# The second product of the first FFN, one level of a seven-product block scheme

## The chip, the cores and the metric

The kernel runs on all 8 NeuronCores of one Trainium2 chip. Each core computes its own 128 of the 1024 output rows, and, because attention and the Fourier mix need the other tokens, the whole first FFN for all 1280 tokens (1024 latent, 256 context). No data goes between cores. The metric is the device time of the slowest core in microseconds, the median over runs.

## The reference, cut to what matters

```python
def swiglu(h, w_in, w_out):
    hu = h @ w_in                       # (1280 tokens, 1024) @ (1024, 2 * 2816)
    a, u = hu[..., :D_FF], hu[..., D_FF:]
    return (jax.nn.silu(a) * u) @ w_out # (1280, 2816) @ (2816, 1024)

def macaron_ffn(x, mod, base, g, w_in, w_out):
    h = adaln_norm(x, g, mod, base)
    return x + 0.5 * mod_vec(mod, base + 2) * swiglu(h, w_in, w_out)

x   = macaron_ffn(x,   mod_lat, 0, g_ffn1, w_ffn1_in, w_ffn1_out)   # 1024 tokens
ctx = macaron_ffn(ctx, mod_ctx, 0, g_ffn1, w_ffn1_in, w_ffn1_out)   # 256 tokens
h_lat, h_ctx = adaln_norm(x, g_mix, mod_lat, 3), adaln_norm(ctx, g_mix, mod_ctx, 3)
q, k, v, u, ga, gf = split_projection(h_lat @ w_in)                 # u feeds Re(2-D DFT)
```

The change is in `(silu(a) * u) @ w_out` of the first FFN, called FFN1 here. After it come the mixers, a second FFN and the final norm.

## The kernel before

Every float32 product is made of three float32r matmuls (`three`, lines 631 to 633): an operand is split into a high part (ScalarE copy to float32r) and a low part (VectorE subtraction), and high x high, low x high and high x low are added in PSUM.

**Phase 1** is FFN1's first product. It runs over 22 groups of 128 columns of a or u (`OPS`, line 54; eight operations a group), already as a scheme of seven latent products over halves of tokens and of depth, beside the context tokens. GpSimd forms the sums of weight blocks (`sums_of`, line 2009), ScalarE and VectorE split them into `w_high` and `w_low` six operations ahead (`SLOTS`), TensorE multiplies, and the gated values of a pair of groups land in `a11, a12, a21, a22` (128 x 512) and `aX` and are stored by SyncE to `g_scr`. SyncE's queue also brings the next weights and the adaLN weights that VectorE uses up between its splits (`late_item`).

**Phase 2** is FFN1's second product, 66 steps of `products(n)`. A step loads one 128 x 1024 block of `w_ffn1_out` into `w2raw` (three buffers) and 128 FF rows of gated values into `graw` (two buffers), splits both (`products_high` on ScalarE, `products_low` on VectorE, three buffers each), and multiplies them for 4, 4 and 2 tiles of 128 tokens in three rounds of 22 steps: 24, 24 and 12 matmuls of 512 columns a step. After a round VectorE multiplies PSUM by the gate (`gated_out`), GpSimd adds the residual (`residual`), ScalarE and VectorE form norms, and in the third round TensorE also turns the near tokens (`near_turn`, line 850) and makes the position DFT of the 8 latent tiles (`tile_dft`, 24 matmuls of 256 columns each; seven of them between products and the eighth behind the last).

**Behind it** come the Q strips (`rows_times` over 8 weight strips, 6 matmuls each), `context_turn`, the U strips and the K/V strips. All engines work through a fixed program order and wait on semaphores; DMAs go through SyncE's queue in order.

The lines that give the pace of phase 2:

```python
def product_load(n): ...  sp.wait_ge(pr_lo, 2 * (n - 3) + 1)   # low part of the weights of step n - 3
def gated_load(n): ...    sp.wait_ge(pr_lo, 2 * (n - 2) + 2)   # low part of the values of step n - 2
def products_high(n): ... act.wait_ge(*step_used(n - 3))       # TensorE is through with step n - 3
```

## Time and profile before

| what | value |
|---|---|
| median of 3 runs | 1299.2 us (1297.96 to 1300.54) |
| the profiled execution, slowest core's device time | 1298.97 us |
| its span in the trace (core 4) | 1296.9 us; the eight cores 1288.4 to 1296.9 us |
| TensorE busy | 1228.6 us, 95% of the span |
| VectorE, ScalarE, GpSimd busy | 792.0, 512.4, 177.3 us |
| mean granted TensorE clock | 0.969 on core 4, 0.969 to 0.984 over the cores |

Device time and span differ by about 2 us, which lie outside the first and last instruction. Matmuls overlap in the pipeline, so the busy time of one (some 395 ns for 512 columns) is about 1.7 times the distance between the starts of two; costs are counted in starts.

### The profile page before, as it was taken

What the parts mean: (1) busy time and instruction counts of PE and PEld (TensorE: products, weight loads), DVE (VectorE), ACT (ScalarE), POOL (GpSimd) and SP (SyncE); (2) the same over time, 40 slices, a digit from 0 to 9 for tenths busy, and PEclk for the clock granted to TensorE, in tenths of its full rate; (3) what the DMA queues carried; (4) which work ended last, traced back from release to release, by engine and by line L of the source; (5) the groups of instructions that cost most, each with busy time, mean ns of one, the idle gap of its engine ahead of it and who ended that gap; (6) DMA issues with size and microseconds to landing.
All of it is one profiled execution on the core that took longest, in us unless ns stands there. A gap on an engine that the chain in (4) does not pass through costs nothing.

```text
span 1296.9 us, 16298 instructions; the slowest of 8 cores (1288.4 to 1296.9 us)
## 1 busy us (share of the span) xinstructions
PE 1228.6 (95%) x6218; PEld 1022.6 (79%) x6218; DVE 792.0 (61%) x1090; ACT 512.4 (40%) x754; POOL 177.3 (14%) x113
## 2 busy tenths in 40 slices
PE   5799999999999999999899999999998989978997
PEld 3287888888888888888788888888887977866886
DVE  4677666655665666656534343435657657788776
ACT  7462222322222223222233223323545445666664
POOL 0123113211311132113000011001401100000000
PEclk9999999999999999999999999999999998998887
DMA  9712243233332454544385436434845623498994
GB/s 286 233 34 80 91 128 109 89 114 103 117 107 89 140 161 133 160 130 139 122 246 178 146 124 212 149 141 148 238 152 176 188 83 100 137 283 278 275 320 146
DMA packets 117553, 203.79 MB, mean 157 GB/s; under 512 B 8548, under 2 KB 54884, under 8 KB 117476
## 3 DMA queue, kind: packets, MB, share of 16 engines
q1 hardware_dynamic: 117280, 202.68, 50.7%
q8 instruction: 49, 0.80, 0.3%
q14 instruction: 28, 0.23, 0.1%
q10 hardware_dynamic: 164, 0.06, 0.0%
q0 software_dynamic: 32, 0.02, 0.0%
HBM read 187.76 MB, written 14.97 MB: 156 GB/s over the span
## 4 chain that ended last, share of the span: by engine, by line
PE 79%; DVE 8%; DMA 6%; ACT 3%; issue 2%; SPq 2%; POOL 1%; DVEq 0%; ACTq 0%
PE ps L631 25%; PE ps L633 24%; PE ps L632 24%; DMA strip<-in_w_ffn_out_dram 4%; DVE slo L1787 2%; PE ps L762 1%; DMA ada<-in_w_ada_dram 1%; PE ps L981 1%; SPq L474 1%; ACT shi L1318 1%; PE ps L640 1%; DMA strip<-in_w_attn_branch_dram 0%; SPq L468 0%; PE ps L850 0%; PE ps L970 0%
## 5 line engine op out<-in xcount | busy, mean ns | idle before, releaser
L1129 ACT ACTIVATE w_high<-raw 128x512 fp32r<-128x512 f32 x172 | 107.8, 629 | 307.1 <-PE ps L633 198.1
L1489 DVE TENSOR_TENSOR w_low<-raw,w_high 128x512 fp32r<-128x512 f32 x172 | 134.5, 785 | 129.9 <-ACT w_high L1129 128.0
L1518 DVE TENSOR_TENSOR W2L<-w2raw,W2H 128x1024 fp32r<-128x1024 f32 x66 | 86.7, 1314 | 178.5 <-ACT W2H L1259 178.4
L631 PE MATMUL ps<-W2H,gH 128*128 128x512 f32 x440 | 174.5, 397 | 3.3 <-DVE gL L1518 3.3
L632 PE MATMUL ps<-W2L,gH 128*128 128x512 f32 x440 | 174.0, 395 | 0.0
L633 PE MATMUL ps<-W2H,gL 128*128 128x512 f32 x440 | 173.9, 395 | 0.0
L1787 DVE TENSOR_TENSOR slo<-strip,shi 128x1024 fp32r<-128x1024 f32 x118 | 145.0, 1258 | 29.2 <-ACT shi L1318 28.3
L1259 ACT ACTIVATE W2H<-w2raw 128x1024 fp32r<-128x1024 f32 x66 | 70.0, 1061 | 207.3 <-PE ps L633 199.2
L1318 ACT ACTIVATE shi<-strip 128x1024 fp32r<-128x1024 f32 x118 | 122.5, 1056 | 57.8 <-PE ps L633 30.4
L631 PEld LDWEIGHTS ps<-W2H,gH 128*128 128x128 f32 x440 | 83.4, 189 | 22.6 <-DVE gL L1518 3.8
L631 PE MATMUL ps<-Ch,w_high 128*128 128x256 f32 x352 | 99.3, 282 | 0.6 <-DVE w_low L1489 0.6
L633 PE MATMUL ps<-Ch,w_low 128*128 128x256 f32 x352 | 99.4, 282 | 0.0
L632 PE MATMUL ps<-Cl,w_high 128*128 128x256 f32 x352 | 99.2, 282 | 0.0
L633 PEld LDWEIGHTS ps<-W2H,gL 128*128 128x128 f32 x440 | 83.2, 189 | 19.3
L2013 POOL TENSOR_TENSOR raw<-raw 128x512 f32<-128x512 f32 x21 | 37.4, 1781 | 446.3 <-DVE w_low L1489 446.3
L632 PEld LDWEIGHTS ps<-W2L,gH 128*128 128x128 f32 x440 | 83.3, 189 | 18.8
L2007 POOL TENSOR_TENSOR raw<-raw 128x512 f32<-128x512 f32 x63 | 92.0, 1460 | 4.9
L1689 DVE SCALAR_TENSOR_TENSOR late_acc<-late_w,cond,late_acc 128x512 f32<-128x512 f32 x98 | 73.0, 744 | 0.0
L631 PEld LDWEIGHTS ps<-Ch,w_high 128*128 128x128 f32 x352 | 67.0, 190 | 3.8 <-DVE w_low L1489 1.1
L632 PEld LDWEIGHTS ps<-Cl,w_high 128*128 128x128 f32 x352 | 67.0, 190 | 2.7
L2040 POOL TENSOR_TENSOR acc<-acc,Hf 128x1024 f32<-128x1024 f32 x10 | 25.5, 2566 | 311.6 <-DVE acc L1524 283.4
L633 PEld LDWEIGHTS ps<-Ch,w_low 128*128 128x128 f32 x352 | 67.0, 190 | 0.0
(330 smaller groups left out, 2675.2 us busy)
## 6 DMA issues: line engine op xcount, KB each, us to landing
w2raw<-in_w_ffn_out_dram SPq DMA_DIRECT2D x66, 512.0 KB, 3.8
late_w<-in_w_ada_dram SPq DMA_DIRECT2D x112, 256.0 KB, 2.9
raw<-in_w_ffn_in_dram SPq DMA_DIRECT2D x22, 1024.0 KB, 5.7
strip<-in_w_ffn_in_dram SPq DMA_DIRECT2D x44, 512.0 KB, 12.3
strip<-in_w_in_dram SPq DMA_DIRECT2D x32, 512.0 KB, 4.8
g_scr<-a SPq DMA_DIRECT2D x44, 256.0 KB, 2.1
graw<-g_scr SPq DMA_DIRECT2D x44, 256.0 KB, 2.7
strip<-in_w_ffn_out_dram SPq DMA_DIRECT2D x22, 512.0 KB, 13.5
```

Of the source, the lines that this page charges most:

```text
L631: pe.matmul(out, lh, rh, start=start, stop=False, skip_group_check=shared)
L632: pe.matmul(out, lh, rl, start=False, stop=False, skip_group_check=shared)
L633: return pe.matmul(out, ll, rh, start=False, stop=stop, skip_group_check=shared)
L1129: act.activation(w_high[j % SLOTS][:, :, :], block_of(op, g), ACT.Copy).then_inc(w_hi, 1)
L1259: act.activation(W2H[n % 3][:, :], w2raw[n % 3][:, :], ACT.Copy).then_inc(pr_hi, 1)
L1318: act.activation(shi[split_of(p)[0]][:, :], strip[slot][:, :], ACT.Copy).then_inc(strip_hi, 1)
L1489: dve.tensor_tensor(w_low[j % SLOTS][:, :, :], block_of(*OPS[j]), w_high[j % SLOTS][:, :, :].bitcast(F32), ALU.subtract).then_inc(w_lo, 1)
L1518: return dve.tensor_tensor(dst, a, b, ALU.subtract)
L1689: dve.scalar_tensor_tensor(dst[:, :], late_w[n % 3][:, :], cond[:, k, s:s + 1], dst[:, :], ALU.mult, ALU.add).then_inc(done, 1)
L1787: dve.tensor_tensor(slo[split_of(p)[0]][:, :], strip[raw_of(p)[0]][:, :], shi[split_of(p)[0]][:, :].bitcast(F32), ALU.subtract).then_inc(s ...
L2007: return pool.tensor_tensor(dst, a, b, ALU.subtract)
L2013: pool.tensor_tensor(s1, s3, s1, ALU.add).then_inc(w_sum, 1)
```

## The change

FFN1's second product becomes one level of a scheme of seven block products. Tokens are cut in two halves of five tiles (`HALF_TILES`: four latent and one context each), FF into even and odd 128-row blocks (11 pairs), columns into two halves of 512. Seven products of 11 steps each (77 steps) multiply 5 token tiles by 128 FF rows by 512 columns: 15 matmuls of 512 columns a step. In phase 1 GpSimd forms four sums of gated values per pair for the latent and four for the context tokens (in place, behind the stores of the raw ones), and SyncE stores all seven blocks. In phase 2 GpSimd forms the sums of weight blocks for five of the seven products. VectorE (ScalarE for the first product) takes the partial sums out of PSUM between products. The first two steps are split while phase 1's last operations run. The position DFT moves from between the products to between the Q strips.

```diff
-NSTEP = 3 * NF
-TILES = [0, 1, 2, 3, 6, 7, 4, 5, 8, 9]
+NPROD = 7
+NSTEP = NPROD * NPAIR
+HALF_TILES = ((0, 1, 2, 3, 8), (4, 5, 6, 7, 9))
+W2_SUMMED = (0, 2, 3, 4, 5)
+SUM_BANKS = 2 * ((0, 2, 4, 7, 1),) + 3 * ((3, 6, 5, 0, 2),) + 2 * ((4, 7, 1, 3, 6),)
+OPENS = (0, 2, 5)
+NEAR_AFTER = (71, 72, 73, 75)
+ADDED_AT = {26 + j: j for j in range(NQ)}
+ADDED_AT.update({60 + j: NQ + j for j in range(NQ)})
...
@@ sync
                 if second and i < NPAIR - 1:
+                    if op == "S2":
+                        context_raw(i)
+                    if op == "S3":
+                        context_sums(i)
...
+                    if op == "A12":
+                        sums_first(i - 1)
+                    if op == "A22":
+                        sums_second(i - 1)
...
             def product_load(n):
...
+                    sp.wait_ge(pr_lo, 2 * (n - 3) + 1)
+                    if n - 3 < NPAIR:
+                        sp.wait_ge(w_sum, w2_summed(n - 3))
...
+                sp.dma_start(w2raw[n % 3][:, 0:D if x == 0 else NT], T["w_ffn1_out"][f * P:(f + 1) * P, w]).then_inc(w2_in[n % 3], 16)
...
@@ tensor
+                for q in range(NQ):
+                    if i == 0:
...
+                            pe.wait_ge(half_out, OUT_FROM + NQ * (x - 2) + q + 1)
+                    w = slice(q * P, (q + 1) * P)
+                    mm = three(ps[:, SUM_BANKS[x][q], :], gH[s][:, w], gL[s][:, w], W2H[s][:, :], W2L[s][:, :], i == 0 and x in OPENS, last, True)
...
+            pe.wait_ge(half_out, OUT_FROM + 5 * NQ + 1)
+            pe.wait_ge(near_set, KD)
             for k in range(KD):
                 if k % 2 == 0:
                     pe.wait_ge(near_lo, k // 2 + 1)
                 rows_times(ST_Q + k, 4, Hh[:, k, OWN], Hl[:, k, OWN], k == 0, k == KD - 1)
+                if k >= 1:
+                    tile_dft(k - 1)
+            tile_dft(NB - 1)
...
@@ scalar
+                if x in W2_SUMMED[1:]:
+                    act.wait_ge(w_sum, w2_summed(n))
+                else:
+                    act.wait_ge(w2_in[n % 3], 16 * (n // 3 + 2))
...
             for j in range(8, NOP):
+                if j == OP["S3", NGRP - 1]:
+                    products_high(0)
+                    products_high(1)
...
@@ vector
+            def sums_out(x):
+                for q in range(NQ):
+                    t2, t1 = HALF_TILES[0][q], HALF_TILES[1][q]
+                    product = ps[:, SUM_BANKS[x][q], :]
+                    dve.wait_ge(tile_done, NQ * x + q + 1)
...
+                    elif x == 3:
+                        mv = plus(acc[:, t2, D1], product, acc[:, t2, D0])
...
+            def gated_out(x, qs):
+                for q in qs:
...
+                    times(acc[:, t, h], acc[:, t, h], gate_of(q)[:, h]).then_inc(x_gated, 1)
...
+            for n in range(2, NSTEP):
+                x, i = divmod(n - 2, NPAIR)
+                if i == 0 and x >= 2:
+                    sums_out(x - 1)
                 products_low(n)
+                if x in (5, 6) and i < 2:
+                    gated_out(x - 1, ((0, 1, 2), (3, 4))[i])
...
@@ gpsimd
+            def latent_sums(i):
+                pool.wait_ge(g11, i + 1)
+                pool.wait_ge(g21, i + 1)
+                pool.wait_ge(st21, 32 * i + 16)
+                pool.tensor_tensor(a21[:, :], a21[:, :], a11[:, :], ALU.add).then_inc(s_sum, 1)
...
+            def w2_sums(n):
...
+                else:
+                    less(loaded, loaded, kept).then_inc(w_sum, 1)
+
+            for i in range(NPAIR):
+                sums_of(2 * i + 1)
+                context_sums(i)
+                if i < NPAIR - 1:
+                    sums_of(2 * i + 2)
+                    latent_sums(i)
...
+            for n in range(2 * NPAIR, 6 * NPAIR):
+                if n in ADDED_AT:
+                    residual(ADDED_AT[n])
+                w2_sums(n)
```

## Rows read from the trace of the kernel before

**Rows 1.** The page, part 1: busy time, share of the span, instructions.

```profile
PE 1228.6 (95%) x6218; PEld 1022.6 (79%) x6218; DVE 792.0 (61%) x1090; ACT 512.4 (40%) x754; POOL 177.3 (14%) x113
```

**Rows 2.** Stages by time: length, busy (instructions) per engine, clock, DMA share, GB/s.

```profile
130.00:639.00 509.00, 509.00 (x2734) 437.30 (x2733) 316.20 (x488) 130.42 (x221) 112.55 (x76) 1.00 0.41 121
...
648.00:893.00 245.00, 245.00 (x1055) 198.77 (x1054) 95.95 (x113) 80.07 (x106) 10.80 (x5) 0.99 0.53 168
893.00:984.00 91.00, 89.09 (x485) 76.78 (x484) 54.67 (x66) 44.58 (x67) 17.38 (x9) 0.98 0.61 186
984.00:1003.00 19.00, 14.52 (x72) 11.50 (x71) 18.86 (x20) 14.61 (x18) 5.70 (x2) 1.00 0.57 177
1003.00:1019.00 16.00, 15.40 (x130) 15.10 (x129) 15.13 (x19) 9.03 (x14) 5.24 (x4) 1.00 0.57 185
```

**Rows 3.** TensorE in order of time around phase 2's start: start, duration, idle before.

```profile
641.21 0.47 PE L631 MATMUL ps<-B22H,w_high 128*128 128x512 f32 x1 [1.49 <-DVE uT L1521]
...
647.56 0.50 PE L631 MATMUL ps<-W2H,gH 128*128 128x512 f32 x1 [3.32 <-DVE gL L1518]
...
651.23 0.48 PE L631 MATMUL ps<-W2H,gH 128*128 128x512 f32 x1
```

**Rows 4.** Groups of instructions by line, shapes apart: count, busy us, mean ns, idle before.

```profile
L1518 DVE TENSOR_TENSOR W2L<-w2raw,W2H 128x1024 fp32r<-128x1024 f32 x66 | 86.7, 1314 | 178.5 <-ACT W2H L1259 178.4
...
L1518 DVE TENSOR_TENSOR gL<-graw,gH 128x512 fp32r<-128x512 f32 x44 | 30.1, 684 | 0.3 <-ACT gH L1263 0.3
...
L1259 ACT ACTIVATE W2H<-w2raw 128x1024 fp32r<-128x1024 f32 x66 | 70.0, 1061 | 207.3 <-PE ps L633 199.2 <-DMA w2raw<-in_w_ffn_out_dram 8.1
...
L1263 ACT ACTIVATE gH<-graw 128x512 fp32r<-128x512 f32 x44 | 27.1, 616 | 0.9 <-DMA graw<-g_scr 0.9
...
L2007 POOL TENSOR_TENSOR raw<-raw 128x512 f32<-128x512 f32 x63 | 92.0, 1460 | 4.9
...
L2040 POOL TENSOR_TENSOR acc<-acc,Hf 128x1024 f32<-128x1024 f32 x10 | 25.5, 2566 | 311.6 <-DVE acc L1524 283.4 <-DMA Hf<-in_x_dram 28.2
...
L1524 DVE TENSOR_TENSOR acc<-ps,bc_gate 128x512 f32<-128x512 f32 x20 | 12.3, 683 | 6.0 <-PE ps L633 5.9
...
L1755 DVE SCALAR_TENSOR_TENSOR Hl<-acc,tok_rinv,Hh 128x1024 fp32r<-128x1024 f32 x8 | 10.2, 1279 | 0.0
```

**Rows 5.** VectorE in order of time, around GpSimd's first two residuals.

```profile
769.51 4.27 DVE L1524 TENSOR_TENSOR acc<-ps,bc_gate 128x512 f32<-128x512 f32 x7
773.70 2.45 DVE L1518 TENSOR_TENSOR W2L<-w2raw,W2H 128x1024 fp32r<-128x1024 f32 x1
...
778.22 1.23 DVE L1518 TENSOR_TENSOR W2L<-w2raw,W2H 128x1024 fp32r<-128x1024 f32 x1 [1.47 <-ACT W2H L1259]
```

**Rows 6.** GpSimd in order of time, the same stretch.

```profile
770.29 4.78 POOL L2040 TENSOR_TENSOR acc<-acc,Hf 128x1024 f32<-128x1024 f32 x2 [129.28 <-DVE acc L1524]
```

**Rows 7.** DMA issues of the whole run: count, KB each, median us to landing.

```profile
w2raw<-in_w_ffn_out_dram SPq DMA_DIRECT2D x66, 512.0 KB, 3.8
...
g_scr<-a SPq DMA_DIRECT2D x44, 256.0 KB, 2.1
graw<-g_scr SPq DMA_DIRECT2D x44, 256.0 KB, 2.7
```

**Rows 8.** Waits in phase 1 (200 to 640 us): total us, times, longest.

```profile
POOL raw L2013 <- DVE w_low L1489: 318.7, 16, 21.1
...
ACT w_high L1129 <- POOL raw L2007: 87.7, 16, 5.7
```

**Rows 9.** TensorE's waits from 640 to 1060 us: total us, times, longest.

```profile
PE ps L631 <- DVE slo L1787: 7.7, 5, 2.7
...
PE ps L850 <- DVE near_t L1763: 1.9, 1, 1.9
```

**Rows 10.** TensorE in order of time: first and last of one DFT tile's 24 matmuls.

```profile
983.79 0.28 PE L631 MATMUL ps<-Hh 128*128 128x256 f32 x1
...
986.54 0.28 PE L633 MATMUL ps<-Hh,Hl 128*128 128x256 f32 x1
```

More of the change, by code:

```diff
@@ L817, in products @@
             def products(n):
-                r, f = n // NF, n % NF
+                x, i = divmod(n, NPAIR)
                 pe.wait_ge(pr_lo, 2 * n + 2)
-                s = n % 3
-                for t in TILES[0:4] if r == 0 else TILES[8:10] if r == 2 else TILES[4:8] if f == NF - 1 else range(4, 8):
-                    bank = bank_of(t)
-                    if f == 0 and r == 0:
-                        for free in (((silu11, NPAIR), (g11, NPAIR), (vec_copied, 1)), ((c21_set, NGRP),), ((c12_set, NGRP),), ((u3_set, NGRP), (gX, NPAIR)))[t]:
-                            pe.wait_ge(*free)
-                    if f == 0 and r == 1:
-                        pe.wait_ge(x_gated, 2 * (t - 4) + 2)
-                    if f == 0 and r == 2:
-                        pe.wait_ge(x_gated, 12)
-                    w = slice((t % 4) * P, (t % 4 + 1) * P)
-                    for half in range(2):
-                        h = half_of_d(half)
-                        mm = three(ps[:, bank + half, :], gH[s][:, w], gL[s][:, w], W2H[s][:, h], W2L[s][:, h], f == 0, f == NF - 1)
-                    if f == NF - 1:
+                s, last = n % 3, i == NPAIR - 1
@@ L836, in products @@
                         mm.then_inc(tile_done, 1)
-                if f < NF - 1:
+                if not last:
                     mm.then_inc(w2_used, 1)
@@ L2029, in _, with context_sums @@
             less(s4, a12_0, s2).then_inc(w_sum, 1)
-            for g in range(1, NGRP):
-                sums_of(g)
+            def context_sums(i):
+                b0, b1, b2, b3 = (aX[:, b * P:(b + 1) * P] for b in range(4))
+                pool.wait_ge(gX, i + 1)
+                pool.wait_ge(stX, 32 * i + 16)
+                pool.tensor_tensor(b2, b0, b2, ALU.add).then_inc(s_sum, 1)
+                pool.wait_ge(s_sum, 8 * i + 1)
+                less(b0, b1, b0).then_inc(s_sum, 1)
+                pool.wait_ge(s_sum, 8 * i + 2)
+                less(b1, b2, b1).then_inc(s_sum, 1)
+                pool.wait_ge(s_sum, 8 * i + 3)
+                less(b3, b3, b1).then_inc(s_sum, 1)
+                pool.wait_ge(s_sum, 8 * i + 4)
@@ L2033, in _ @@
+            for i in range(NPAIR):
[4 more added lines that the diff above has]
+                    latent_sums(i)
+            for n in range(3):
+                w2_sums(n)
             pool.wait_ge(vec_copied, 1)
             pool.dma_start(vec_scr, vec_row[:, :]).then_inc(vec_saved, 16)
[L2036 to L2040 removed]
@@ L2042, in _, with residual @@
-            for pos in range(NB):
-                residual(pos)
+            latent_sums(NPAIR - 1)
+            for n in range(3, NPAIR):
+                w2_sums(n)
+            def residual(j):
+                t, d = PIECES[j]
+                h = half_of_d(d)
+                pool.wait_ge(*((half_out, OUT_FROM + j + 1) if j < NQ else (x_gated, j - NQ + 1)))
+                pool.wait_ge(*piece_landed(j))
+                pool.tensor_tensor(by_chunk(acc[:, t, h]), by_chunk(acc[:, t, h]), x_piece(j), ALU.add).then_inc(x1_set, 1)
@@ L2044, in _ @@
+            for n in range(2 * NPAIR, 6 * NPAIR):
+                if n in ADDED_AT:
+                    residual(ADDED_AT[n])
+                w2_sums(n)
+            for j in range(2 * NQ, 3 * NQ):
+                residual(j)
             for r in range(4):
@@ L2047, in _ @@
                                    ALU.subtract).then_inc(near_lo, 1)
-            for pos in range(NB, NKT):
-                residual(pos)
+            for j in range(3 * NQ, NPIECE):
+                residual(j)
             for d in range(4):
```

421 lines of the change are left out of this document (255 added, 166 removed).

## Prediction

> **What bounds the kernel now.** I read the busy times first: TensorE is busy 95% of the span, no other engine above 61% [rows 1]. Then the stages by time: in phase 1 and in the first two rounds of phase 2 TensorE has no idle time at all (509.00 of 509.00 us, 245.00 of 245.00), and the other engines have at most 62% there [rows 2]. So both are bound by the number of matmul columns, and a matmul removed is worth the distance of two starts. For that distance I take the first two rounds: 1055 matmuls in 245 us, of which some 1.4 us are a slow start (below), so 243.6 / 1055 = 0.231 us for 512 columns at the 2.4 GHz level (granted clock 0.99) [rows 2]. Third I looked for what TensorE waits for around phase 2: 1.49 us before phase 1's last operation, 3.32 us before the first product [rows 3], 1.9 us for the shifted near tokens and 7.7 us for the low parts of strips [rows 9]. Behind the 3.32 us the first ten matmuls start 3.67 us apart from first to tenth, where nine distances would be 2.08 us: that wait also cost 1.6 us at the 1.2 GHz level [rows 3].
>
> **Products.** Before: 44 steps of 24 matmuls and 22 of 12, 1320. After: 77 steps of 15, 1155. 165 fewer by 0.231 us are 38.1 us off. A step shrinks from 24 x 0.231 = 5.54 us to 15 x 0.231 = 3.47 us, and everything that feeds it has to keep that pace.
>
> **The boundary.** Steps 0 and 1 are now split ahead of phase 1's last operation, and their banks are free by then, so step 0 follows that operation at once. The 3.32 us and the 1.6 us of low clock go: 4.9 us off. The two low parts of step 0 stand on VectorE ahead of the combination that releases the last operation (the 1.49 us wait); the gated values they need are requested about 8 us earlier, three operations of 12 x 0.231 us, and land in 2.7 us [rows 7], so I add nothing; if they came late, the wait would grow by their 1.5 us.
>
> **What a step needs of each engine.** ScalarE: W2H at 512 columns 0.62 us, by the gH row, and gH at 640 columns some 0.73 (0.616 plus a quarter of the 0.445 us by which 1024 columns cost more): 1.35 of 3.47 us [rows 4]. VectorE: 0.68 us for 512 columns (gL), and 0.82 for 640 (1.23 less 0.68 for the second 512, a quarter of it more): 1.5 us [rows 4, 5]. GpSimd: one sum of 512 columns, 1.46 us [rows 4], in five of seven products. Each alone fits. But VectorE and GpSimd stand in each other's way: a W2L that takes 1.23 us alone took 2.45 us when it started at 773.70, while GpSimd's residuals ran to 775.07; it ended 1.1 us behind them, that is, it waited and then ran [rows 5, 6]. The seven gate products beside them, which read one operand from PSUM, took 0.61 us each and felt nothing [rows 5]. So W2L, gL and GpSimd's sum add up: 2.96 of 3.47 us. That still fits, with half a microsecond over. In ten steps (26 to 30, 60 to 64) GpSimd also adds half a residual, 2566 / 2 = 1283 ns [rows 4]: 4.24 us, 0.77 over the step, 7.7 us in all if nothing caught it. The splits run three steps ahead (ScalarE starts when step n-3 is through, 6.9 us before step n begins, for a chain of 0.62 + 0.73 + 0.82 = 2.2 us when nobody blocks it), so 2 to 4 us of each group of five are caught. Bounds: nothing, and 7.7 us; I take 3 us on, nearer to the lower end because both groups are short.
>
> The Trainium skill, in "SBUF — State Buffer", section "SBUF: two separate sides", calls this an exclusive lock that VectorE operations with two SBUF inputs and GpSimd operations hold for a whole instruction; the blocked side gets no share. The trace agrees (2.45 us against 1.23). Taken strictly, with no slack, it gives the 7.7 us, a time of 1261.4 us, in place of the 3.
>
> **Loads.** A step brings 256 KB of weights and 320 KB of values, 0.59 MB in 3.47 us: 170 GB/s, where the third round ran 186 at a DMA share of 0.61 [rows 2]. The first product reads whole weight rows (0.85 MB a step, 245 GB/s) and shares its 38 us with two gate vectors (1 MB), the DFT table (1 MB) and the last stores (1.3 MB): about 11 MB, the first two steps being there already. 168 GB/s at a share of 0.53 would be 317 at a full one [rows 2], 12 MB in 38 us. It fits narrowly; with three buffers I take nothing, and 3 us for the upper bound.
>
> **Between products.** VectorE takes five partial sums out of PSUM, 0.683 us each [rows 4]. Where the next product uses the same banks (third to fourth, fourth to fifth, sixth to seventh), TensorE waits for the first of them; VectorE reaches it behind the splits of one more step, which end some 3.3 us into the last step (2.2 and one wait of 1.1 for GpSimd), so the first is out at 4.0 us against a step of 3.47: 0.6 us, three times, 1.8 us on (0 to 2 us each). From then on VectorE's 0.68 us and TensorE's 3 x 0.231 = 0.69 us for a tile keep pace. The first product is taken out by ScalarE with a tile's lead and costs nothing.
>
> **Near tokens.** They are now turned in the gaps behind steps 71, 72, 73 and 75, two steps after their norms, over three banks instead of four. The 1.9 us wait [rows 9] and most of the 1.8 us of lower clock in that stage (0.98 of 91 us) [rows 2] go: 3 us off, between 0 and 3.7.
>
> **Behind the last product.** Here cover is lost: seven of eight DFT tiles (24 matmuls in 986.54 - 983.79 + 0.12 = 2.87 us each [rows 10]) move behind the last product, and the norms of the second half of tokens with them. Counted from the last product's end, VectorE: one low part behind, sums out 5 x 0.68 to 3.5 us, slo, gates 5 x 0.69, slo to 9.8; then in turn one scale, one token low part (1.28 [rows 4]) and one strip low part (as W2L, 1.23 at most [rows 5]) per tile to 22.6. GpSimd adds five half residuals from 5.5 us to 12. ScalarE's norms and highs stay 1 to 2 us ahead of VectorE. TensorE has 8 x 1.39 us of Q strips and 8 x 2.87 of DFT, 34.1 us, and a wait of 0.75 for the first sum: its tile 2 needs VectorE at 11.6 and gets there at 12.0, tile 3 at 14.6 (16.2), tile 4 at 17.8 (20.4). It stays the later one and ends at 34.4. But then the spectrum's scaling and split stand bare, which the Q strips hid before: U strips start 5.4 us later, where context turns fill some 4 (16 us [rows 2] less 96 matmuls of U strips, 11.5), and their third strip waits 2.8 us for ScalarE and VectorE. With the U strips, the K/V strips start 54.0 us behind the last product. Before, it was 984 to 1019, 35 us [rows 2], with one DFT tile; the seven moved tiles are 20.1 us. Net 1.1 us off; the strips' waits of 7.7 us are replaced, not removed.
>
> **Phase 1.** GpSimd gets four sums of 512 columns and four of 128 per pair, at most 8 x 1.46 = 11.7 us in 52 us. It waits 318.7 us in 16 waits now, some 20 of a group's 26 us [rows 8]. The context sums end about when the next blocks' splits are done, the latent sums come behind those blocks' sums. ScalarE already waits up to 5.7 us for block sums [rows 8] while TensorE has no idle time. The in-place sums make the next pair's gate wait for a store (2.1 us [rows 7]), which lands within a microsecond of when it is needed, six operations before TensorE would notice. Nothing; the price if that cover is gone is the last rival.
>
> **Sum.** -38.1 - 4.9 + 3 + 1.8 - 3 - 1.1 = -42.3 us on the profiled execution's own 1298.97 us: 1256.7 us. That execution stands at the median (1299.2), so no correction. A difference of 0.2%, 2.6 us, is about what a measurement of this kernel can tell from none.
>
> **Rivals.** (1) Columns set the pace, as summed: 1250 to 1262, chance 0.60. (2) The weight ring sets the pace in the 44 steps of the later summed products. A load is requested behind gL of three steps before; landing (2.7 to 3.8 us [rows 7]), GpSimd's sum, W2H, W2L and gL follow. Unblocked that is 6.3 us for three steps, of 10.4. With VectorE blocked twice for 1.46 us, GpSimd once for 0.82 and the slow landing it is 11.1, 3.7 us a step, 10 us in all; with half a residual in each too, 12.4, 4.13 a step, 29 us. So 1264 to 1283, middle 1273; for it speaks the 2.45 us of [rows 5], against it that all would have to meet every step. Chance 0.20. (3) The tail behind the last product takes most back: GpSimd's residuals block VectorE's gates and low parts there (2.45 against 1.23 us), the chain to the last token low part grows by half, TensorE waits and falls to 1.2 GHz: 8 us more, 1265. Chance 0.10. (4) The bounds' lower ends meet (no lock, no transition waits): 1250 or less, 0.06. (5) Slower: phase 1's block sums come late. Were the value sums in front of them (8 x 1.46 plus two landings of 2.1, 15.9 us), the 12 us by which those operands are early now (six operations of 26 / 8 us, less 5.7 of waiting [rows 8] and 1.5 of splits) would be used up by 4 us in each of ten pairs: 40 us, just about no gain; from 4.2 us a pair on the kernel is slower, and at 8 us it is at 1337. TensorE's full 509.00 us and GpSimd's long waits speak against it [rows 2, 8]. Chance 0.04.
>
> **Range and chances.** The likeliest gives 1256.7. The range takes in (2) to near its middle and the lower ends of the bounds: 1247 to 1275. Faster by over 0.2%: cases 1 to 4 and a small part of 5, 0.96; within 0.2%: 0.01; slower: 0.03.
>
> **What would show it.** Right: 1155 product matmuls 0.231 us apart; no idle time before the first; steps of 3.47 us in all seven products; idle time of half a microsecond on partial sums; TensorE nearly full through the Q strips, then 1 to 3 us waits on spectrum and strips; phase 1 still full. Wrong: TensorE waiting for W2L or gL in steps with sums, W2L well above 0.68 us in most steps, waits on w_low in phase 1, or a granted clock near 0.9 behind the last product.

## The result, and the profile after

The change made the kernel slower: 1312.7 us, the median of four executions (1309.2 to 1320.2), against 1298.8 us; ratio 1.0113, 95% interval 1.0068 to 1.0158. The forecast was 1256.7 us with 0.96 on faster. Run again on another chip beside three variants (r_after below), it gave 1.0087 (1.0048 to 1.0126). An execution in which one die takes over 1% longer than the other at a lower clock, or that is over 1.5% above the fastest of its kernel, is left out of the ratios and counts only where low clocks are counted; a low clock on one die can do that, so some ratios below rest on one or two executions.

The profiled execution took 1313.1 us, its span on core 2 is 1311.5. Page, part 1, answering [rows 1]:

```profile
PE 1215.3 (93%) x6053; PEld 1013.0 (77%) x6053; DVE 851.0 (65%) x1137; ACT 513.6 (39%) x781; POOL 351.4 (27%) x266
```

TensorE has 165 matmuls fewer, but only 13 us less busy time, on a longer span (core 4 before, core 2 now). The cores differ: cores 0, 1, 4 and 5 have mean granted clocks of 0.972 to 0.974 and spans of 1279.7 to 1293.1 us; cores 2, 3, 6 and 7 have 0.944 to 0.953 and 1296.2 to 1311.5 (core 2). Before, all eight had 0.969 to 0.984. I measured the stages between the first and last matmuls on named tiles:

| stretch (us) | before, 8 cores | forecast | after, cores 0, 1, 4, 5 | after, cores 2, 3, 6, 7 |
|---|---|---|---|---|
| first `B11H` to first `W2H` matmul (phase 1) | 583.5 to 584.5 | 580.5 | 605.4 to 615.8 | 622.8 to 629.5 |
| first to last `W2H` matmul (products) | 335.5 to 338.7 | 277.5 | 279.4 to 283.7 | 278.8 to 286.4 |
| last `W2H` to last `specH` matmul (behind) | 35.5 to 36.9 | 54.0 | 61.6 to 62.5 | 61.6 to 62.8 |

The forecast column applies the terms of the prediction to the stages of before (583.8 less 3.3 of idle time; 335.5 - 38.1 - 20.1 - 1.6 - 3 + 3 + 1.8). Phase 1, priced at nothing, lost 25 to 35 us against it on the good cores and some 45 on the others; the products 2 to 9, the stretch behind them 8.

**Phase 1, the store.** Waits on core 0 from 200 to 640 us (total us, times, longest), answering [rows 8]:

```profile
POOL aX L2158 <- DMA g_scr<-aX: 153.2, 8, 21.4
...
ACT w_high L1200 <- POOL raw L2129: 103.3, 16, 7.7
POOL raw L2135 <- DVE w_low L1575: 79.1, 11, 10.7
ACT a L1281 <- DMA g_scr<-a: 78.4, 8, 11.8
```

The last line is new: once per pair, ScalarE stands idle for some 10 us ahead of its silu into `a11`, until the store of the difference that GpSimd left in that buffer has landed. One such pair on core 0, by engine in order of time (start, duration, what; in brackets the idle time before and what ended it):

```profile
406.88 0.33 SPq L531 DMA_DIRECT2D late_w<-in_w_ada_dram  x1
...
408.35 1.61 POOL L2129 TENSOR_TENSOR a<-a,a 128x512 f32<-128x512 f32 x1 [2.75 <-DVE a L1610]
...
410.30 0.39 PE L701 MATMUL ps<-B21H,w_low 128*128 128x512 f32 x1
...
411.03 1.78 DVE L1775 SCALAR_TENSOR_TENSOR late_cacc<-late_w,cond,late_cacc 128x512 f32<-128x512 f32 x1
412.88 0.33 SPq L531 DMA_DIRECT2D late_w<-in_w_ada_dram  x1
413.26 1.97 SPq L538 DMA_DIRECT2D g_scr<-a  x4
417.36 0.60 ACT L1281 ACTIVATE a<-ps 128x512 f32<-128x512 f32 x1 [10.12 <-DMA g_scr<-a]
...
418.51 0.69 DVE L1575 TENSOR_TENSOR w_low<-raw,w_high 128x512 fp32r<-128x512 f32 x1 [5.71 <-ACT w_high L1200]
```

ScalarE is idle from 407.24. Not all of the 10.12 us is the store's: the matmuls whose result the silu reads end at 410.69 (`B21H`), and without the store ScalarE waits for them too (e_u3, below). The difference is made by 409.96, in time for that. But SyncE, in order, first has to issue a late load, which waits for VectorE's use of its buffer (ended 412.81; it took 1.78 us beside GpSimd's sums, the one at 406.07 without them 0.74). The store is the second of the four that leave from 413.26 on, and the silu starts at 417.36, 6.7 us behind its matmuls. Over the ten pairs these delays are 4.2 to 9.4 us (means of the cores 5.4 to 6.2). In the last four pairs the store leaves as soon as the difference is made; there the difference is late, because GpSimd waits 5.7 to 6.0 us for the store of the raw `a21` (core 0). ScalarE's next high parts, VectorE's low parts and at 421.88 TensorE (1.41 us) are late. TensorE is busy for 491.1 of the 510 us from 130 to 640; before, 509.00 of 509.00 [rows 2].

**Phase 1, the first pair.** GpSimd, then ScalarE, then TensorE on core 0:

```profile
119.09 0.46 POOL L2158 TENSOR_TENSOR aX<-aX 128x128 f32<-128x128 f32 x1 [16.27 <-DMA g_scr<-aX]
119.64 1.54 POOL L2129 TENSOR_TENSOR aX<-aX 128x128 f32<-128x128 f32 x3
121.26 1.29 POOL L2135 TENSOR_TENSOR raw<-raw 128x512 f32<-128x512 f32 x1
122.62 3.98 POOL L2129 TENSOR_TENSOR raw<-raw 128x512 f32<-128x512 f32 x3
```

```profile
125.28 1.67 ACT L1200 ACTIVATE w_high<-raw 128x512 fp32r<-128x512 f32 x3 [5.25 <-POOL raw L2129]
```

```profile
129.28 0.77 PE L699 MATMUL ps<-B22H,w_high 128*128 128x512 f32 x1 [5.68 <-DVE uT L1607]
129.85 0.63 PE L700 MATMUL ps<-B22L,w_high 128*128 128x512 f32 x1
```

The same weight sums on GpSimd, and the same wait of TensorE, in the kernel before (core 0):

```profile
119.31 4.04 POOL L2007 TENSOR_TENSOR raw<-raw 128x512 f32<-128x512 f32 x3
```

```profile
126.03 0.47 PE L631 MATMUL ps<-B22H,w_high 128*128 128x512 f32 x1 [1.43 <-DVE uT L1521]
```

GpSimd waits 16.27 us for the store of pair 0's context blocks, and the weight sums of group 2 stand behind that wait. ScalarE waits for them, VectorE's low parts and the sums behind those wait for ScalarE, and TensorE idles 5.68 us (3.9 to 6.0 on the cores at full clock in the kernels that have this; 1.4 in the kernel before). Windows of TensorE on core 2 (length, busy (instructions), granted clock, DMA share, GB/s) show what followed:

```profile
125.00:130.00 5.00, 2.91 (x7) 0.68 0.15 53
130.00:135.00 5.00, 5.00 (x28) 0.98 0.58 180
...
165.00:290.00 125.00, 125.00 (x584) 0.80 0.34 105
...
310.00:640.00 330.00, 320.14 (x1685) 0.98 0.46 139
```

and on core 0:

```profile
130.00:135.00 5.00, 5.00 (x18) 0.58 0.67 211
...
165.00:290.00 125.00, 120.21 (x638) 0.99 0.39 118
```

Behind the idle time the clock is 0.5 for some 3 to 7 us (the 1.2 GHz level; matmuls 0.43 us apart on core 0). On cores 2, 3, 6 and 7 it falls once more at 137 to 138 us, to 0.80 to 0.81, between the two levels, and stays there until some 295 us though TensorE is full: 584 matmuls in 125 us, where a kernel without either (r_u3first, below) has 676, so 17 us lost, and 3 more from 140 to 165. The two groups of cores are only 14 us apart in phase 1 (means 611 and 626), since the slower ones idle less: 8 to 11 us from 130 to 640, against 14 to 19.

**Phase 2.** TensorE's waits on core 0 from 640 to 1060 us, answering [rows 9]:

```profile
PE ps L699 <- DVE slo L1901: 5.5, 2, 3.6
PE ps L699 <- DVE acc L1607: 4.9, 3, 1.8
PE ps L699 <- DVE gL L1604: 4.5, 3, 2.7
PE ps L699 <- ACT acc L1343: 2.1, 1, 2.1
```

The boundary did what was said: the first product follows without a wait. Where nothing waits, a window shows a pace a little better than priced, 178 matmuls in 40 us, 0.225 us each, against 0.231 [rows 2]:

```profile
820.00:860.00 40.00, 40.00 (x178) 1.00 0.55 174
```

The waits are in two places: for gL in the first steps (4.9 us in all, mean of the eight cores) and for partial sums at hand-overs between products (4.2 us, 0.8 of them for ScalarE's copies of the first product). In the first steps the DMA engines are full (share 1.00) while TensorE waits:

```profile
700.00:710.00 10.00, 6.66 (x24) 0.88 1.00 338
```

### The profile page after: what moved, and what is told of

It reads as the page before. It is cut to its first block, busy times and chain, and to the rows that moved or that the text cites. A ratio compares the mean times of both kernels' runs of the same rounds, so it can differ in the third digit from the quotient of the medians.

```text
span 1311.5 us, 16426 instructions; the slowest of 8 cores (1279.7 to 1311.5 us)
## 1 busy us (share of the span) xinstructions
PE 1215.3 (93%) x6053; PEld 1013.0 (77%) x6053; DVE 851.0 (65%) x1137; ACT 513.6 (39%) x781; POOL 351.4 (27%) x266
## 4 chain that ended last, share of the span: by engine, by line
PE 51%; DVE 13%; DMA 12%; issue 10%; POOL 8%; ACT 5%; SPq 1%; DVEq 0%; POOLq 0%; ACTq 0%
PE ps L699 15%; PE ps L700 15%; PE ps L701 15%; DMA g_scr<-a 3%; DMA strip<-in_w_ffn_out_dram 3%; POOL w2raw L2129 3%; DVE slo L1901 2%; DMA w2raw<-in_w_ffn_out_dram 2%; PE ps L830 1%; PE ps L708 1%; DMA g_scr<-aX 1%; DVE late_acc L1775 1%; POOL raw L2129 1%; DMA strip<-in_w_ffn_in_dram 1%; ACT shi L1399 1%
## 5 line engine op out<-in xcount | busy, mean ns | idle before, releaser
L699 PE MATMUL ps<-W2H,gH 128*128 128x512 f32 x385 | 152.1, 395 | 12.7 <-DVE gL L1604 8.1
L701 PE MATMUL ps<-W2H,gL 128*128 128x512 f32 x385 | 151.1, 392 | 0.0
L700 PE MATMUL ps<-W2L,gH 128*128 128x512 f32 x385 | 151.0, 392 | 0.0
L1604 DVE TENSOR_TENSOR W2L<-w2raw,W2H 128x512 fp32r<-128x512 f32 x66 | 59.9, 908 | 85.0 <-ACT W2H L1324 84.9
L699 PEld LDWEIGHTS ps<-W2H,gH 128*128 128x128 f32 x385 | 73.1, 190 | 30.2 <-DVE gL L1604 15.2
L1324 ACT ACTIVATE W2H<-w2raw 128x512 fp32r<-128x512 f32 x66 | 41.8, 633 | 135.9 <-PE ps L701 82.9
L701 PEld LDWEIGHTS ps<-W2H,gL 128*128 128x128 f32 x385 | 73.0, 189 | 15.4
L700 PEld LDWEIGHTS ps<-W2L,gH 128*128 128x128 f32 x385 | 73.0, 190 | 15.0
L1604 DVE TENSOR_TENSOR gL<-graw,gH 128x640 fp32r<-128x640 f32 x77 | 75.5, 981 | 9.7 <-ACT gH L1326 9.6
L1775 DVE SCALAR_TENSOR_TENSOR late_acc<-late_w,cond,late_acc 128x512 f32<-128x512 f32 x98 | 79.6, 812 | 0.0
```

The lines of the kernel that those rows point to most:

```text
L699: pe.matmul(out, lh, rh, start=start, stop=False, skip_group_check=shared)
L700: pe.matmul(out, lh, rl, start=False, stop=False, skip_group_check=shared)
L701: return pe.matmul(out, ll, rh, start=False, stop=stop, skip_group_check=shared)
L1324: act.activation(W2H[n % 3][:, :], w2_plain(n), ACT.Copy).then_inc(pr_hi, 1)
L1604: return dve.tensor_tensor(dst, a, b, ALU.subtract)
L1775: dve.scalar_tensor_tensor(dst[:, :], late_w[n % 3][:, :], cond[:, k, s:s + 1], dst[:, :], ALU.mult, ALU.add).then_inc(done, 1)
```

## The experiments

Theory 1: the store. Theory 2: GpSimd's sums slow VectorE in phase 1 by themselves. Theory 3: the low clock is the main loss. The first four kernels tell them apart; "phase 1" is the first row of the table, on the cores without the stretch at 0.81 unless said.

**e_u3.** The difference goes to another buffer.

```diff
-less(a11[:, :], a12[:, :], a11[:, :]).then_inc(s_sum, 1)
+less(u3[:, :], a12[:, :], a11[:, :]).then_inc(s_sum, 1)     # stored from u3
-act.wait_ge(st11, 16 * i)                                   # silu into a11
+act.wait_ge(s_sum, 8 * (i - 1) + 6)
+if not second and i > 0: dve.wait_ge(st11, 16 * i)          # next write of u3
```

> The difference a12 - a11 is written to u3 instead of over a11 and stored from there; ScalarE's silu into a11 waits for GpSimd's sum, not for a store; VectorE's next write of u3 waits for that store. Nothing else changes. Theory 1 (ScalarE's wait for the store of a11, behind SyncE's in-order queue, is what stalls phase 1): the wait of the silu into a11 falls from 86 to 90 us in all to under 15 us, the first product begins at 586 to 594 us on a core with a granted clock of 0.97 instead of 605 to 616, and the kernel takes 1285 to 1297 us. Theory 2 (GpSimd's added sums slow VectorE by themselves, whoever waits for the store): the first product stays at 603 us or later and the kernel at 1306 us or more. Theory 3 (the low granted clock of 0.80 on some cores in phase 1 is the main loss): cores with a good clock gain as in theory 1, the slowest core still shows 0.80 and the kernel stays within 8 us of 1312.7.

1298.1 us, ratio 0.9937 (0.9872 to 1.0001); phase 1 587.9 to 593.7 us, on the others 610 to 615. The silu's wait from 200 to 640 us (core 0) falls from 78.4 to 38.7 us: 7.0 for TensorE's matmuls in two pairs (3.5 us each), the rest for the sum itself:

```profile
ACT a L1281 <- POOL u L2131: 31.7, 6, 6.6
```

More than the 15 I expected, which left out the time until the matmuls end; the silu starts at most 3.2 us behind them. TensorE idles 1.5 to 4.1 us from 310 to 640 us (8 to 14 in the changed kernel). Theory 1 holds for some 20 us on the good cores (means 590 against 611 us); theory 3 for the rest: four cores still had 0.80.

**e_sp.** SyncE issues the stores one slot earlier.

```diff
 if op == "A21":
     raw_third(i - 1)
+    sums_first(i - 1)
 if op == "A12":
-    sums_first(i - 1)
-if op == "A22":
     sums_second(i - 1)
```

> SyncE issues the two pairs of stores of the latent sums one slot earlier in its order (sums_first behind raw_third in the slot of A21, ahead of that slot's late load; sums_second in the slot of A12). Theory 1: the store of a11 leaves about 3 us earlier after each even A12, the silu's wait falls from 10 us to about 6 us each time, the first product begins at 596 to 606 us on a core with a good clock, and the kernel takes 1297 to 1307 us. Theory 2: no change of phase 1 beyond 3 us, the kernel within 5 us of 1312.7. Against both: SyncE, which now waits for GpSimd ahead of a load of the late modulation, could hold back that load; then VectorE's late items come later and the first product moves behind 616 us.

Phase 1 591.4 to 596.2 us on four cores, better than expected; the silu's wait 49.9 us (core 4). There is no ratio: 1300.6 us stands alone, the median of all six is 1307.5. The store's place in SyncE's queue was most of the damage: some 18 of the 22 us of e_u3 on the cores at full clock.

**e_nostore.**

GpSimd makes all sums of gated values, but none is stored; phase 2 loads raw blocks in their place, and the silu waits for the sum.

```diff
-GATED_AT = (0, 2, 4, 3, 1, 5, 6)
+GATED_AT = (0, 2, 1, 0, 1, 2, 1)
-sums_first(i - 1); sums_second(i - 1); context_sums(i)   # stores only
```

> All sums of gated values in phase 1 are still made by GpSimd, in place, but none of them is stored; phase 2 loads the raw blocks a12, a21, a22 in their place (so the output is not the reference's). Theory 1: with no store to wait for, the first product begins at 585 to 593 us on a core with a good clock, the kernel at 1283 to 1296 us. Theory 2: the sums still share memory with VectorE, so the first product stays at 603 us or later and the kernel at 1305 us or more.

Ratio 0.9874 (0.9763 to 0.9984); phase 1 586.9 to 590.4 us. All of GpSimd's sums are there and the loss to the store is gone: theory 2 falls for phase 1 as a whole. The sums do lengthen VectorE's work (core 0, 130 to 640 us: `w_low` 865 ns on average instead of 775 before, the late updates 844 to 894 instead of 745), but VectorE has idle time for that. Whether it cost time where such an update held up SyncE, as in the pair shown above, no run tells apart.

**e_nosum.** The sums themselves are left out too.

```diff
-context_sums(i)
 if i < NPAIR - 1:
     sums_of(2 * i + 2)
-    latent_sums(i)
```

> The sums of gated values in phase 1 and their stores are left out altogether; phase 2 loads the raw blocks a12, a21, a22 in their place (so the output is not the reference's). Theories 1 and 2 both: phase 1 is as in the kernel before, the first product begins at 583 to 587 us, and the kernel takes 1276 to 1290 us (product stage 280 us, as in the changed kernel). Theory 3 (a low clock that does not come from phase 1's idle time): the slowest core still shows a granted clock near 0.80 between 150 and 300 us, and the kernel stays above 1295 us. If the low clock is gone here but not with the sums, it goes with the sums or the idle time.

1271.8 us, ratio 0.9724 (0.9633 to 0.9814); phase 1 580.0 to 581.2 us, as forecast. Three of five executions had no stretch at 0.81. What the three kernels before share, and this one lacks, is the sums and the idle time at 125 us. That led to theory 4 and the next four.

**p_first.** Theory 4 alone.

```diff
 sums_of(2 * i + 1)
+if i == 0:
+    sums_of(2)
 context_sums(i)
```

> The changed kernel with one line moved: GpSimd makes the weight sums of group 2 ahead of pair 0's context sums, which wait for a store. Theory 4 (that wait holds back the weight sums of group 2 by 3.4 us, TensorE idles 4 to 5.7 us near 125 us, its clock then falls to 0.50 for some us, and on one to three pairs of cores it stays at 0.81 until 290 us, which costs those cores some 20 us): the idle time near 125 us is back at 1.4 us, no drop to 0.50 follows there, and stretches at 0.81 in phase 1 are no more frequent than in the kernel before (at most half of the executions); the first product begins at 598 to 609 us on a core with full clock (the waits for the store of a11 are left), the kernel takes 1288 to 1300 us in executions without a stretch. Rival (the stretch at 0.81 comes from the load of the added sums, whatever happens near 125 us): at least one pair of cores at 0.81 in nearly every execution, and 1305 us or more.

The idle time and the clock near 0.5 at 125 us are gone. 1305.4 us, ratio 1.0012 (0.9951 to 1.0073): with the wait for the store left, no gain on the kernel before. Four of ten executions had the stretch; the others took 1297 to 1306 us, above the 1288 to 1300 expected, and phase 1 602.6 to 620.8 us instead of 598 to 609.

**p_u3first.** Both repairs, the diffs of e_u3 and p_first together.

> Both repairs of phase 1: the difference a12 - a11 goes to u3, and the weight sums of group 2 go ahead of pair 0's context sums. Theories 1 and 4 together: TensorE idles in phase 1 as in the kernel before, the first product begins at 582 to 587 us after the first B11H matmul, and the kernel takes 1266 to 1276 us where no pair of cores has a stretch at 0.81 (product stage 280 us, its end to the transform 45 us, as in the changed kernel); 1285 to 1296 us where one has. Rival (0.81 from the load of the sums): nearly all executions at 1288 us or more.

1279.1 us, ratio 0.9789 (0.9683 to 0.9895); phase 1 582.2 to 588.3 us on all eight cores, clock 0.976 to 0.982. Phase 1 is as expected, the kernel 3 us above the range, since the products took 278 to 292 us.

**p_feed.** Both repairs, and the loads of the gate vectors and of the transform table are issued later.

```diff
-if n == 6:    # gate vectors
+if n == 12:
-if n == 7:    # transform table
+if n == 22:
```

> As the kernel with both repairs of phase 1, and SyncE issues the two broadcast gate loads at step 12 instead of 6 and the transform table at step 22 instead of 7 (its split at steps 27 and 29): away from the first product, where TensorE waits 4 to 5 us for gated blocks. Theory 5 (these 2 MB slow the loads of the first product, and a late first product makes ScalarE late with the copies after it): the waits for gL in the first 11 steps fall from 4 to 5 us to under 2, the stage takes 275 to 277 us instead of 279 to 284, and the kernel gains 3 to 6 us on the one with both repairs alone. Rival (the first product's own loads, 840 KB a step, set its pace): the waits stay, gain under 1.5 us. Against: the table's split may delay later steps by 1 to 2 us.

Ratio 0.9795 (0.9638 to 0.9952), no gain that can be told. The start waits fell from 5.5 to 1.6 us (means of eight cores), but the wait at the hand-over from the third to the fourth product grew from 2.4 us (mean) to 3.5 to 6.1 us on the six cores at full clock. Three x pieces are issued ahead of the weights there (758.69 us on core 4). So the theory was half of it.

**b_late.** The kernel before, with the idle time put in.

```diff
+if g == 2:
+    for z in range(8): pool.tensor_tensor(vecs[:, :], ident[:, :], ident[:, :], ALU.add)
 sums_of(g)
```

> The kernel before, with nothing of the change, and eight small additions of 128x128 on GpSimd ahead of the weight sums of group 2, so that these come some 4 us late. Theory 4 (idle time of 4 to 5 us near 125 us brings the clock down): TensorE idles 4 to 6 us near 125 us, the granted clock falls to 0.50 behind it on every core, and at least one pair of cores stays at 0.81 until about 290 us in most executions: 1313 to 1322 us. Rival (the low clock comes from the load of the added sums, the idle time matters only for itself): no more stretches than in the kernel before, and 1302 to 1306 us in an execution without one.

1312.3 us, ratio 1.0032 (0.9974 to 1.009). The clock falls on every core, as theory 4 has it, but the profiled execution is back at full clock behind it (core 4):

```profile
125.00:130.00 5.00, 0.10 (x1) 0.93 0.00 0
130.00:135.00 5.00, 4.74 (x11) 0.50 0.36 115
...
165.00:290.00 125.00, 125.00 (x672) 1.00 0.38 112
```

Five of ten executions had a low pair of cores, against six of 19 of the kernel before beside it. Idle time without the added sums does not bring the stretch reliably: as I put it, theory 4 fails here.

**q_spread.** Both repairs, and the loads of phase 2 that are not its weights and values are spread over the steps.

```diff
-AGAIN_AT = {14: (0, 1, 2, 3), 29: (4,), 32: (5, 6, 7), 34: (8,), 62: ...
+AGAIN_AT = {17: (0,), 18: (1,), 20: (2,), 21: (3,), 29: (4,), 36: (5,), 39: (6,), 41: (7,), 48: (8,), 62: ...
```

with the gate vectors at steps 12 and 15, the table at 45, the small tables at 38.

> Base: the kernel with both repairs of phase 1. SyncE issues the gate loads at steps 12 and 15, the transform table at step 45 (split at 50 and 52), the small tables at step 38, and the x pieces one to a step (17, 18, 20, 21, 29, 36, 39, 41, 48) instead of in bursts of three and four. Theory 5, mended (bursts of other loads in SyncE's one queue come ahead of the next step's weights and make the weight sum, ScalarE and VectorE late, first for gL at the start and, when that is repaired, at the hand-over from the third product to the fourth): both waits fall below 1.5 us together with the others between products, the stage takes 271 to 275 us instead of 279 to 291, the kernel 1266 to 1273 us against 1278. Rival (the first product's own loads are too many, and the hand-overs wait for VectorE's order, not for loads): the stage stays at 278 us or more, the kernel at 1275 or more.

Ratio 0.9748 (0.9681 to 0.9815); the executions without the stretch took 1270.5 to 1273.3 us. Start waits 1.7 us, the stage 277.3 us (means of eight cores; 284.6 in p_u3first). The hand-overs still wait 3.3 us (4.4 in p_u3first), where less than 1.5 was expected.

**q_strip.** As q_spread, and the third U strip is split ahead of the context pieces.

```diff
     hi_to(9 + z)          # and lo_to(9 + z) on VectorE
+hi_to(11)                 # and lo_to(11)
 for d in range(4):
```

> The kernel with the loads spread, and ScalarE and VectorE split the third U strip ahead of the eight shifted context pieces instead of behind them. Theory 6 (VectorE's order alone makes the third U strip wait 3.57 us): that wait falls under 0.5 us, the U strips take 12.5 to 13.5 us instead of 16.5, and the kernel gains 3 to 3.6 us on the one with the loads spread. Rival (the context pieces come later by the same time and the K/V strips wait for them): the gain is under 1 us.

The U strips take 13.3 us on six cores, 13.4 and 14.4 on the others (16.5 before it). The best execution, 1267.0 us, is the lowest of all; ratio to the kernel before 0.9718 (0.9623 to 0.9814), from two executions: the other six of eight had a low pair of cores and took 1287 to 1309 us. Against q_spread the times are too spread to show 3 us.

**q_tail.** Both repairs; left out are GpSimd's last five half residuals, down to one column in 128.

```diff
+f = slice(0, 1 if j >= 3 * NQ else P)      # x pieces of the last product
-pool.tensor_tensor(by_chunk(acc[:, t, h]), by_chunk(acc[:, t, h]), x_piece(j), ALU.add)
+pool.tensor_tensor(by_chunk(acc[:, t, h])[:, :, f], by_chunk(acc[:, t, h])[:, :, f], x_piece(j)[:, :, f], ALU.add)
```

> Base: the kernel with both repairs of phase 1. Left out: GpSimd adds the last five half residuals, behind the last product, over 1 column in 128 only (the output is not the reference's). Theory 7 (behind the last product GpSimd's additions block VectorE's gates and strips, which have both operands in SBUF): the gates take 0.8 to 0.9 us each instead of 1.28, slo 1.2 instead of 2.3 to 2.7, and from the last product to the transform it takes 41.5 to 43.5 us instead of 45.2. Rival (the gates cost 1.28 us by their two SBUF operands alone, GpSimd or not): gates stay at 1.2 us or more and the stretch gains under 1 us.

From the last product to the transform 42.1 to 42.2 us instead of 45.1 to 46.1. The five gates behind the last product (core 4 from 905 to 975 us: busy us, mean ns), first with both repairs (r_u3first), then here:

```profile
L1610 DVE TENSOR_TENSOR acc<-acc,bc_gate 128x512 f32<-128x512 f32 x5 | 6.4, 1341 | 0.0
```

```profile
L1610 DVE TENSOR_TENSOR acc<-acc,bc_gate 128x512 f32<-128x512 f32 x5 | 3.1, 680 | 0.0
```

Theory 7 holds, and the gate costs 0.68 us with GpSimd's additions cut.

**q_thin.** Both repairs; left out are GpSimd's weight sums of phase 2 from the third product on, down to one column in 512.

```diff
-kept, loaded = w2sum[i][:, :], w2raw[n % 3][:, 0:NT]
+f = slice(0, NT if x == 0 else 1)
+kept, loaded = w2sum[i][:, f], w2raw[n % 3][:, f]
```

> Base: the kernel with both repairs of phase 1. Left out: GpSimd makes the sums of w_ffn1_out for the third to sixth product over 1 column in 512 only (the output is not the reference's). Theory 8 (the sums block VectorE's low parts, 0.91 and 0.98 us on average where 0.68 and 0.82 are free, and lengthen the chain from load to product, which shows at the hand-overs): W2L and gL return to 0.68 and 0.82 us in those products, the hand-over waits fall under 1 us each, the stage takes 274 to 278 us. Rival (the waits come from loads alone): the low parts get shorter, the stage stays at 279 to 287 us.

Ratio 0.9715 (0.9624 to 0.9806). Low parts on core 4 from 725 to 880 us, first with both repairs (r_u3first), then here:

```profile
L1604 DVE TENSOR_TENSOR gL<-graw,gH 128x640 fp32r<-128x640 f32 x45 | 47.6, 1057 | 3.4 <-ACT gH L1326 3.3
L1604 DVE TENSOR_TENSOR W2L<-w2raw,W2H 128x512 fp32r<-128x512 f32 x35 | 32.8, 937 | 36.7 <-ACT W2H L1324 36.6
```

```profile
L1604 DVE TENSOR_TENSOR gL<-graw,gH 128x640 fp32r<-128x640 f32 x45 | 37.0, 823 | 1.7 <-ACT gH L1326 1.7
L1604 DVE TENSOR_TENSOR W2L<-w2raw,W2H 128x512 fp32r<-128x512 f32 x35 | 25.5, 730 | 52.5 <-ACT W2H L1324 52.5
```

Hand-over waits 0.2 us on average (4.4 in p_u3first), start waits unchanged (5.9), stage 278.0. So the hand-overs wait because of GpSimd's sums, the start because of loads. Which part of the sums does it is not shown: the edit shortens VectorE's low parts, but also the sum itself, which stands between load and split (1.45 us, now 0.30), and in p_feed and q_spread the order of the loads moved these waits too.

**r_after, r_u3, r_u3first, r_u3late**, on one chip, for the clock. The last puts the idle time back into the kernel with both repairs:

```diff
 if i == 0:
+    for z in range(8): pool.tensor_tensor(vecs[:, :], ident[:, :], ident[:, :], ALU.add)
     sums_of(2)
```

> The changed kernel once more, beside the next three on one chip. In all its executions so far one to three pairs of cores show a granted clock of 0.81 from about 140 to 290 us. Theory 9 (the idle time of 4 to 5.7 us near 125 us, with the added sums behind it, brings this stretch): every execution has it again, 1309 to 1320 us. Rival (it is a matter of the chip, and comes and goes as in the kernel before): about half of the executions have it, those without take 1300 to 1305 us.

> The kernel with a12 - a11 in u3 alone, which keeps the idle time near 125 us. Theory 9: every execution has a pair of cores at 0.81 from 140 to 290 us, 1294 to 1312 us. Rival: about half have it, those without take 1279 to 1285 us.

> The kernel with both repairs of phase 1, without the idle time near 125 us. Theory 9: at most half of the executions have a pair at 0.81, as in the kernel before; the others take 1277 to 1284 us. Rival (the sums alone bring it): nearly every execution has it, 1294 us or more.

> The kernel with both repairs of phase 1, and the idle time near 125 us put back by other means: eight small additions of 128x128 on GpSimd ahead of the weight sums of group 2. TensorE idles 4 to 6 us there and the clock falls to 0.50 for some us. Theory 9: nearly every execution has a pair at 0.81 from 140 to 290 us, 1295 to 1312 us. Rival (that stretch has nothing to do with this idle time): as many as in the kernel with both repairs, and the others at 1284 to 1290 us.

| kernel | idle at 125 us | added sums | ratio to before | executions with a pair of cores at a mean clock of 0.96 or less, wherever it fell |
|---|---|---|---|---|
| before | 1.4 us | no | | 6 of 23 |
| r_after | 4 to 6 us | yes | 1.0087 (1.0048 to 1.0126) | 12 of 12 |
| r_u3 | 4 to 6 us | yes | 0.9967 (0.9915 to 1.0018) | 13 of 13 |
| r_u3late | 4 to 6 us | yes | 0.9852 (0.9755 to 0.9950) | 7 of 8 |
| r_u3first | 1.6 us | yes | 0.9769 (0.9709 to 0.9828) | 1 of 6 |

TensorE on core 4 of r_u3first, then of r_u3late:

```profile
125.00:130.00 5.00, 5.00 (x29) 1.00 0.66 208
...
165.00:290.00 125.00, 125.00 (x676) 1.00 0.41 127
```

```profile
125.00:130.00 5.00, 2.98 (x7) 0.50 0.15 55
...
165.00:290.00 125.00, 125.00 (x587) 0.80 0.34 105
```

Theory 9 holds: with the added sums in the kernel, this idle time brings the stretch in nearly every execution, and without it the kernel has no more stretches than the one before. Counted the same way over all chips, it is 56 of 57 executions with the idle time and the sums, 18 of 48 with the sums alone (six of them q_strip's eight), and 21 of 66 of the kernel before. The traces say where: all seven kept with both have pairs of cores at 0.81 from 136 to 139 us on, of the eight with the sums alone only q_strip has one in phase 1, from 131 us. So the idle time is not needed for a stretch. The ratio of r_u3late rests on two executions, one with the stretch and one without. The one without it took 1278.5 us, those with it and no other disturbance 1292 to 1302.

## Why the prediction was wrong, point by point

- **Phase 1: the step that failed.** It said that the store "lands within a microsecond of when it is needed, six operations before TensorE would notice. Nothing". Measured, the silu starts some 6 us behind its matmuls, once per pair (means of the cores 5.4 to 6.2), and TensorE notices. In the pair shown SyncE holds the store 3.3 us behind a late load, and the silu starts 4.1 us after the first of the four is issued; I took 2.1 us from [rows 7], and the median is now 3.4 (256 KB). On a core at full clock that is some 22 us (means, e_u3 and e_nostore against the changed kernel: 21.6 and 23.3). I had counted the sums and one wait, and followed neither SyncE's queue around the store nor what stands behind ScalarE's.
- **Phase 1 again: GpSimd's own queue.** "The context sums end about when the next blocks' splits are done" is right in time and still missed the cost: for pair 0 the weight sums end at 126.6 instead of 123.4 us on core 0, where phase 1 began 0.9 us earlier ([rows 8] begin at 200 us and do not show this place), and TensorE, with no lead there, idles 4 to 6 us. Idle time and half clock cost 6 us (r_u3late against r_u3first: 589 to 594 against 582 to 588 us), the stretch at 0.81 behind them 20 us on the slowest core. The fifth rival had late block sums, with 40 us for them, but in every pair, at 0.04, and no clock in it.
- **Products: right in kind.** 1155 matmuls at 0.225 us instead of 0.231. **Boundary: right.**
- **Loads: "I take nothing" was wrong.** The first product waits 4.9 us for gL; 1.7, with the copies behind it, when the other loads are spread (q_spread). My upper bound was 3. "It fits narrowly" took the 38 us as a whole; from 690 to 710 us the DMA engines are at a share of 0.98 to 1.00 (core 0).
- **What a step needs, and between products.** The 3 us for residuals were not seen in their place (waits of at most 0.8 us for gL, on four cores), the 1.8 us for hand-overs were 4.2. Of these 0.8 are ScalarE's copies, which I priced at nothing. The rest is VectorE, which comes to the partial sums late: beside GpSimd's sums W2L and gL are 0.94 and 1.06 us long, and with the sums cut 0.2 us are left (q_thin). The second rival, a ring that paces every step, did not happen: full windows are full. With the clock at 0.88 to 0.96 behind the start waits, the stage took 282 us instead of 277.5.
- **Near tokens: right**, 0.5 us of waits on core 0, at most 1.8 (core 2).
- **Behind the last product: 62 us instead of 54.** I priced the gates at 0.69 us from a gate that read PSUM; with both operands in SBUF and GpSimd adding beside them five take 6.4 us and the whole is 3 us longer (q_tail). The third rival, at 0.10, gave this lock all of 8 us; it was there, but small beside phase 1. The first partial sum is waited for 1.67 us instead of 0.75. The U strips take 16.5 us instead of 14.3: the third waits 3.57 us (2.8 forecast), by VectorE's order (q_strip: 3.2 off), and behind that wait the clock is at 0.50 for a while (core 2):

```profile
1031.50:1034.50 3.00, 3.00 (x14) 0.50 0.60 174
```

Some 2 us there I have not traced.

With both repairs the kernel takes 1272 to 1283 us where no core has the stretch; of the missing 56 us, phase 1 with its clock was 34 to 39 (p_u3first, r_u3first); the rest is some 5 us in the products, 8 behind them, and 2 to 8 that phase 1 keeps against the forecast. The slowest core before hides some 5 us of the loss: it had a stretch of its own at the end (0.81 from 1190 to 1290 us), and took 278 us behind the strips where core 2 now takes 273. What distinguishes the pairs of cores that get the stretch from those that do not stays open, and so does how idle time and sums bring it about together.

## What to carry to other kernels

An in-place result that has to be stored makes its buffer as late as the store's place in the issuing queue: follow that queue's next entries and what they wait for, not the landing time alone. A wait is charged in full to what ended it: before pricing it, look up when the other things that the instruction needs were there. An instruction that waits for a DMA, put ahead of others on an in-order engine, has to be checked at the place with the least lead, often the first iteration, and not in the steady state. Price an elementwise operation from a row with the same operand memories and the same neighbour engine at work.

## What the runs showed of the hardware

The granted clock took a third value, 0.80 to 0.81, between 1.2 and 2.4 GHz, on pairs of cores (2 and 3 with 6 and 7 in the profiled execution), from 137 to 138 us until some 295 us, and then went back to 1.00 while TensorE stayed nearly as full as before. It also came without the idle time: on q_strip's cores 2 and 3 from 131 us, on cores 0 and 1 of e_nosum and of r_after ahead of it (0.81 from 75 to 95 us), in the products on p_feed's cores 0 and 1 (690 to 780 us), behind them on q_thin's (920 to 985 us), and at the end of the kernel before on cores 0, 1, 4 and 5. The Trainium skill, "TensorE: Matmul & The Clock Gate", Part 1, has a peak-current limiter that takes a whole die to 13/16 of the clock (81%) once three of its cores run dense matmuls, and holds it while the load lasts. The value agrees (0.81); the extent does not: here cores 2 and 3 had it from 165 to 290 us while cores 0 and 1 of their die ran at 0.99 on the same work, and it ended under load.

W2L, with two SBUF operands, took 0.73 us on average with GpSimd's sums cut to one column and 0.94 with the full ones, while VectorE's sums with one PSUM operand stayed at 0.68 in both (15 each, means 682 and 678 ns). That fits the exclusive lock of the Trainium skill, "SBUF — State Buffer", "SBUF: two separate sides".
